# A token-major residual stream with row-tile normalisation, turned back tile by tile for the next stage

## The edit

- The residual stream is token-major: `yr` holds five tiles of tokens (four of 128, one of 64) with the 1024 channels along the row. The down projections and output projections keep a tile of tokens as the stationary operand and move 512 channels of weights; for the 64-token tile two of the three products share one matmul.
- A norm is per row: VectorE alone takes the statistics, centres, scales, and applies gain and bias, which are loaded as rows spread over the partitions. The norm matmuls and `keep_clock` are gone.
- For the next stage each tile is turned by eight PE transposes, and split from PSUM by ScalarE (`x_high`) and VectorE (`x_low`). The tiles go in the order 0, 1, 2, 4, 3; the turns of 0, 1 and 2 stand among the last down matmuls. `lead` turns 4 and 3 and then runs the first two weight blocks.
- The even mixer's input projection and the gate columns use split fp32r products. At the start the weight loads no longer wait for the input, the tables are loaded later, and at the end rows are written without a turn.

```diff
-        yT = sb("yT", [P, DK, T])
+        yr = sb("yr", [P, TT + 1, DM])
...
+        def turned(i):
+
+            if i == 3:
+                return psum[:, 2048:4096].rearrange("p (a u) -> p a u", a=2)[:, :, 512:].rearrange("p a (k t) -> p a k t", t=P)
+            o, t = {0: (3072, P), 1: (512, P), 2: (3072, P), TT: (512, TS)}[i]
+            return psum[:, o:o + DK * t].rearrange("p (a k t) -> p a k t", a=2, t=t)
...
+        def tile_bank(i, p):
+
+            z = i + 1 if p == 1 else 4 + i if i < TT else 0
+            return psum[:, z * 512:(z + 1) * 512]
...
-            act.dma_start(cst[:, P:], cdram[:, P:]).then_inc(consts_in, 16)
-            act.dma_start(lng[:, :, :], ln_g.rearrange("l i (k p) -> p (l i) k", p=P)).then_inc(ln_in, 16)
-            act.dma_start(lnb[:, :, :], ln_b.rearrange("l i (k p) -> p (l i) k", p=P)).then_inc(ln_in, 16)
...
+            def x_high(x, i):
+
+                b = x * (TT + 1) + ORDER.index(i)
+                act.wait_ge(xt_psum, b + 1)
+                xs = x_hi[:, :, tok(i)].rearrange("p (a k) t -> p a k t", a=2)
+                for a in range(2) if i == 3 else [slice(0, 2)]:
+                    ins = act.activation(xs[:, a], turned(i)[:, a], ACT.Copy)
+                ins.then_inc(xh_ready, 1)
...
+                if early:
+                    high_lead(after, 0)
+                    high_lead(after, 1)
+                root(0)
+                root(1)
                 if after is not None:
-                    high_next(0)
-                act.wait_ge(var_ready, ln + 1)
-                act.activation(tok[:, 2, :], tok[:, 2, :], ACT.Sqrt).then_inc(std_ready, 1)
+                    x_high(x, 0)
+                root(2)
                 if after is not None:
-                    high_next(1)
-                if ln == 1:
-                    act.wait_ge(out_done, 3 * 16)
-                for m in range(DK):
-                    act.wait_ge(norm_ready, b + m + 1)
-                    g, c = lng[:, ln, m:m + 1], lnb[:, ln, m:m + 1]
-                    if after is not None:
-                        act.activation(x_hi[:, m, :], yT[:, m, :], ACT.Identity, bias=c, scale=g).then_inc(x_high, 1)
-                    act.activation(yT[:, m, :], yT[:, m, :], ACT.Identity, bias=c, scale=g)\
-                        .then_inc(x_ready if after is None else x_full, 1)
+                    x_high(x, 1)
+                if after is not None and not early:
+                    high_lead(after, 0)
+                root(4)
+                if after is not None:
+                    x_high(x, 2)
+                    if not early:
+                        high_lead(after, 1)
+                root(3)
+                if after is not None:
+                    x_high(x, 4)
+                    x_high(x, 3)
...
+            def x_low(x, i):
+
+                dve.wait_ge(xh_ready, x * (TT + 1) + ORDER.index(i) + 1)
+                xs = [t[:, :, tok(i)].rearrange("p (a k) t -> p a k t", a=2) for t in (x_lo, x_hi)]
+                for a in range(2) if i == 3 else [slice(0, 2)]:
+                    ins = dve.tensor_tensor(xs[0][:, a], turned(i)[:, a], xs[1][:, a].bitcast(F32), ALU.subtract)
+                ins.then_inc(xl_ready, 1)
...
+            def tile_stats(name, c, p, i, scale, order=range(TT + 1)):
+
+                tile_add(name, c, p, i, scale, order)
+                dve.wait_ge(tile_free, 5 * (DOWN_OF[name] + c) + list(order).index(i) + 1)
+                step(dve.bn_stats(nstat[0:rows(i), i, p, :], res(i, p)))
+
+            def norm(ln, name, c, x, scale=None):
+
+
+                def main(i):
+
+                    n = rows(i)
+                    tile_stats(name, c, 1, i, scale, ORDER)
+                    dve.bn_aggr(nrm[0:n, i, 0:2], nstat[0:n, i, :, :]).then_inc(var_ready, 1)
+                    dve.wait_ge(var_ready, ln * (TT + 1) + ORDER.index(i) + 1)
+                    step(dve.scalar_tensor_tensor(res(i), res(i), nrm[0:n, i, 0:1], gain[0:n], ALU.subtract, ALU.mult))
+                    dve.wait_ge(std_ready, ln * (TT + 1) + ORDER.index(i) + 1)
+                    step(dve.reciprocal(nrm[0:n, i, 3:4], nrm[0:n, i, 2:3]))
+                    dve.scalar_tensor_tensor(res(i), res(i), nrm[0:n, i, 3:4], bias[0:n], ALU.mult, ALU.add)\
+                        .then_inc(z_norm, 1)
+                dve.wait_ge(gb_in, 2 * 16 * (ln + 1))
+                for at, i in enumerate(ORDER):
+                    main(i)
+                    if x is not None and at > 0:
+                        x_low(x, ORDER[at - 1])
+                if x is not None:
+                    x_low(x, ORDER[TT])
...
-                def keep_clock(n):
-
-                    for i in range(n):
-                        pe.matmul(bank(3, P), ident, ident, start=True, stop=True)
...
+            def turn_tile(x, i):
+
+                b = x * (TT + 1)
+                if x == 0:
+                    pe.wait_ge(x_in[i], 16)
+                else:
+                    pe.wait_ge(z_norm, (x - 1) * (TT + 1) + ORDER.index(i) + 1)
+                if i == 2:
+                    pe.wait_ge(xl_ready, b + 1)
+                elif i == TT:
+                    pe.wait_ge(xl_ready, b + 2)
+                elif i == 3:
+                    pe.wait_ge(xl_ready, b + 3)
+                for k in range(DK):
+                    last = pe.transpose(turned(i)[:, k // 4, k % 4, :], res(i)[:, k * P:(k + 1) * P], ident[0:rows(i), 0:rows(i)])
+                last.then_inc(xt_psum, 1)
+
+            def lead(F, x, each=None, freed=0):
+
+                b = x * (TT + 1)
+                turn_tile(x, TT)
+                turn_tile(x, 3)
+                pe.wait_ge(tile_free, freed)
+                pe.wait_ge(xh_ready, b + 5)
+                pe.wait_ge(xl_ready, b + 3)
+                for u in range(2):
+                    hi, lo = by_two(F + u)
+                    pe.wait_ge(hi_ready, F + u + 1)
+                    if u == 0:
+                        pe.wait_ge(xl_ready, b + 4)
+                    else:
+                        pe.wait_ge(xl_ready, b + 5)
+                    for o in range(2):
+                        for k in range(DK):
+                            split(halves(2 * u + o), hi[:, k, o, :], x_hi[:, k, :], k == 0, False)
+                    pe.wait_ge(lo_ready, F + u + 1)
+                    for o in range(2):
+                        for k in range(DK):
+                            split(halves(2 * u + o), lo[:, k, o, :], x_hi[:, k, :], False, False)
+                    pe.wait_ge(xl_ready, b + 5)
+                    for o in range(2):
+                        for k in range(DK):
+                            last = split(halves(2 * u + o), hi[:, k, o, :], x_lo[:, k, :], False, k == DK - 1)
+                        if each is not None:
+                            last.then_inc(each, 1)
+                    if each is None:
+                        last.then_inc(blk_done, 1)
...
-                    def down(m, u):
-
-                        pe.wait_ge(lo_ready, m + (F0 + FH + 1))
-                        pe.wait_ge(gu_free, c0 + FH + 1)
-                        pe.wait_ge(y_sum, m + (y0 - 1))
...
+                    def tile_rows(p, u, i):
+
+                        hi, lo = by_rows(F0 + FH + p * DN + u)
+                        out = tile_bank(i, p)
...
                             n = P if h == 0 or k < FH - 1 else FL
-                            if k == FH - 1:
-                                pe.wait_ge(h_ready, c0 + FH + 1)
-                            last = split3(halves(2 + u % 2), hi[0:n, k, :], lo[0:n, k, :], h_hi[0:n, k, :], h_lo[0:n, k, :],
-                                          k == 0, k == FH - 1)
-                        last.then_inc(blk_done, 1)
-
...
-                norm_sums(ln)
-
-            def out_projection(ln, n0, src):
-
-                for i in range(4):
-                    n = n0 + i
-                    v = ring[:, n % RING, :].rearrange("p (k n) -> p k n", k=DK)
-                    pe.wait_ge(ring_full[n % RING], full_at(n))
-                    for c in range(2):
-                        m = 2 * i + c
-                        pe.wait_ge(y_sum, Y_BASE[ln] + m + 1)
-                        for k in range(DK):
-                            last = split(halves(2 + c), v[:, k, c * P:(c + 1) * P], src[:, k, :], k == 0, k == DK - 1)
-                        last.then_inc(y_ready, 1)
-                    pe.wait_ge(y_ready, MIX.index(ln) * DK + m + 1)
-                    pe.sem_inc(blk_done, 1)
-                norm_sums(ln)
+                            a, first, end = h_hi[0:n, k, tok(i)], k == 0, k == FH - 1
+                            if i < TT:
+                                pe.matmul(out, a, hi[0:n, kk, :], start=first, stop=False)
+                                pe.matmul(out, a, lo[0:n, kk, :], start=False, stop=False)
+                                last = pe.matmul(out, h_lo[0:n, k, tok(i)], hi[0:n, kk, :], start=False, stop=end)
```

(165 more changed lines are left out.)

713 lines of the change are left out of this document (276 added, 437 removed).

## The computation

```python
D_MODEL, SEQ, DEC_BATCH, DEC_SEQ, D_FF = 1024, 512, 8, 8, 2752

def layer_norm(x, g, b):
    mu = jnp.mean(x, -1, keepdims=True)
    var = jnp.mean(jnp.square(x - mu), -1, keepdims=True)
    return (x - mu) * lax.rsqrt(var + LN_EPS) * g + b

def swiglu(x, w_in, w_out):
    gate, up = jnp.split(x @ w_in, 2, axis=-1)
    return (jax.nn.silu(gate) * up) @ w_out

for layer in range(2):
    x = layer_norm(DN_ALPHA * x + 0.5 * swiglu(x, w_ffn_in[layer, 0], w_ffn_out[layer, 0]), ln_g[layer, 0], ln_b[layer, 0])
    y = mixer(layer, x)        # even: x @ w_in_even, pooling and gMLP, @ w_out_even; odd: x @ w_in_odd, attention, @ w_out_odd
    x = layer_norm(DN_ALPHA * x + y, ln_g[layer, 1], ln_b[layer, 1])
    x = layer_norm(DN_ALPHA * x + 0.5 * swiglu(x, w_ffn_in[layer, 1], w_ffn_out[layer, 1]), ln_g[layer, 2], ln_b[layer, 2])
```

## The kernel as it stood

| | |
|---|---|
| median of 3 runs | 3246.24 us (3245.65 to 3249.65) |
| the profiled execution's span | 3236.3 us |
| PE busy | 3071.3 us, 95%, 23756 matmul records |
| PE weight load busy | 2809.4 us, 87% |
| DVE, ACT, POOL busy | 1244.0, 971.0, 929.8 us |
| chain that ended last | PE 84%, DVE 7%, issue 3%, DMA 3%, ACT 2% |
| DMA moved | 329.32 MB, mean 102 GB/s |

### Its profile

How to read it: one execution, slowest core, us unless ns; L and a number is a source line. 1 busy time by engine, 2 the same in 40 slices (tenths; PEclk the granted TensorE clock), 3 DMA queues, 4 the chain that set the end, 5 groups by cost and what they waited for, 6 DMA issues and landing times.

```text
span 3236.3 us, 55753 instructions
## 1 busy us (share of the span) xinstructions
PE 3071.3 (95%) x23756; PEld 2809.4 (87%) x23756; DVE 1244.0 (38%) x2515; ACT 971.0 (30%) x1564; POOL 929.8 (29%) x487
## 2 busy tenths in 40 slices
PE   6999999899999999999999799999999988999997
PEld 6999997689999999999899547888878866899997
DVE  3111242431112512114202567777777752311125
ACT  1211120031112311112311554555555551321212
POOL 2333320024343243343432442111111110233331
PEclk9999999999999999999997799999999999999998
DMA  7223221122322232324224102555555572223320
GB/s 151 66 84 92 58 90 54 54 78 66 96 80 67 74 87 63 104 58 95 66 72 155 56 1 96 192 216 192 195 209 208 208 201 72 74 68 89 84 68 29
DMA packets 365906, 329.32 MB, mean 102 GB/s; under 512 B 60469, under 2 KB 345397, under 8 KB 347920
## 3 DMA queue, kind: packets, MB, share of 16 engines
q1 hardware_dynamic: 322264, 180.59, 20.2%
q0 software_dynamic: 21216, 139.89, 12.2%
q10 hardware_dynamic: 22240, 6.17, 0.9%
HBM read 320.39 MB, written 14.58 MB: 104 GB/s over the span
## 4 chain that ended last, share of the span: by engine, by line
PE 84%; DVE 7%; issue 3%; DMA 3%; ACT 2%; POOL 1%; DVEq 0%; POOLq 0%; ACTq 0%
PE psum L1795 57%; PE psum L2077 3%; PE psum L2044 3%; PE psum L2079 3%; PE psum L2078 3%; PE psum L2265 2%; DMA big<-in_cache_l_slc_kv,idx 2%; PE psum L2245 2%; PE psum L2157 1%; PE psum L2179 1%; DVE w_room L1565 1%; PE psum L2128 1%; PE psum L2307 1%; DVE ch_lo L1406 1%; PE psum L1789 1%
## 5 line engine op out<-in xcount | busy, mean ns | idle before, releaser
L651 POOL TENSOR_TENSOR w_sp<-ring,w_sp 128x2048 fp32r<-128x2048 f32 (+2 forms) x162 | 678.4, 4188 | 1335.5 <-ACT w_sp L843 1055.6
L1795 PE MATMUL psum<-x_hi,w_sp 128*128 128x288 f32 x5888 | 1027.1, 297 | 30.8 <-POOL w_sp L651 15.9
L1795 PEld LDWEIGHTS psum<-x_hi,w_sp 128*128 128x128 f32 x5888 | 868.5, 190 | 38.4 <-ACT x_hi L928 11.0
L1795 PE MATMUL psum<-x_lo,w_sp 128*128 128x288 f32 x2944 | 621.5, 296 | 0.0
L1795 PE MATMUL psum<-h_hi,w_sp 128*128 128x288 f32 (+1 forms) x2816 | 502.0, 298 | 0.0
L1795 PEld LDWEIGHTS psum<-x_lo,w_sp 128*128 128x128 f32 x2944 | 472.1, 189 | 0.0
L1795 PEld LDWEIGHTS psum<-h_hi,w_sp 128*128 128x128 f32 (+1 forms) x2816 | 416.5, 188 | 10.5 <-issue 10.1
L843 ACT ACTIVATE w_sp<-ring 128x2048 fp32r<-128x2048 f32 (+1 forms) x162 | 275.5, 1701 | 445.4 <-PE psum L1795 406.7
L1246 DVE TENSOR_TENSOR h_hi<-act_tmp,psum 128x576 f32 (+1 forms) x88 | 66.4, 754 | 870.4 <-ACT act_tmp L882 870.4
L2077 PE MATMUL psum<-ch_hi,w_hi 128*128 128x256 f32 (+1 forms) x1056 | 322.8, 306 | 6.1 <-DVE ch_lo L1406 6.1
L882 ACT ACTIVATE act_tmp<-psum 128x576 f32<-128x576 f32 x88 | 57.3, 651 | 861.3 <-PE psum L1795 861.3
(11 more groups left out here) (276 smaller groups left out, 3402.1 us busy)
## 6 DMA issues: line engine op xcount, KB each, us to landing
ring<-in_w_ffn_in SPq DMA_DIRECT2D x168, 512.0 KB
ring<-in_w_ffn_out SPq DMA_DIRECT2D x32, 640.0 KB
ring<-in_w_ffn_out SPq DMA_DIRECT2D x32, 384.0 KB
ring<-in_w_ffn_out SPq DMA_DIRECT2D x32, 320.0 KB
extras<-in_cache_l_win_kv SPq DMA_DIRECT2D x8, 1024.0 KB, 6.4
out<-in_cache_l_win_kv SPq DMA_DIRECT2D x1, 8064.0 KB
ring<-in_w_in_even SPq DMA_DIRECT2D x6, 1024.0 KB
ring<-in_w_in_odd SPq DMA_DIRECT2D x6, 1024.0 KB
```

Source lines behind the costliest of these rows:

```text
L651: pool.tensor_tensor(w_sp[:, u % 2, 1, 0:w], ring[:, slot, 0:w], w_sp[:, u % 2, 0, 0:w].bitcast(F32), ALU.subtract).then_inc(lo_ready, 1)
L1795: last = pe.matmul(out[:, c], lhsT, rhs[:, c * TH:(c + 1) * TH], start=start, stop=stop)
```

## A guess before measuring

PE was taken to bound the kernel wherever the change acts, except in six norm gaps, at the start and at the end. The terms -6 +12 -20 -20 +15 -20 -22 = -61 us gave 3185 us, range 3155 to 3215.

## Timing with the edit

New time over old: 0.9959, so close to no change.

| | before | after |
|---|---|---|
| median | 3246.24 us (3245.65 to 3249.65, 5 runs) | 3232.94 us (3230.41 to 3237.85, 5 runs) |
| ratio | | 0.9959, interval 0.9946 to 0.9971 |
| profiled execution's span | 3236.3 us | 3233.6 us |
| PE busy | 3071.3 us, 95% | 3013.9 us, 93%, 21525 matmul records |
| PE weight load busy | 2809.4 us | 2599.9 us |

The change made the kernel 13 us faster. The forecast was 61 us faster, 3185 us, with a range that ends at 3215 us.

A forecast was written before the change was run, and what follows sets the result against it.

The forecast's parts named there:

- 1.2 us for its low part ... 11 us until all five tiles are turned: Norms: VectorE needs 4.3 us a tile plus 1.2 for its low part, trailing the last down matmul by some 11 us.
- 9 forecast: Norms: PE idles about 9 us in each of five without filler.
- 3.5 more each were forecast: The two stretches of output projection, norm and next gate and up: +3.5 us each; the output projections alone lose 12 us.
- 20 us won: Even input projection as three fp32r products: channel-major part 64 to 52 us, v part 35 to 27, 20 us won.
- The odd entry, counted as nothing: Last down half of f2, norm and odd input, to the first prompt scores: 0 us difference.
- 6 us won: Down projections: a half goes from 71.0 to 70.2 us with 512-column matmuls of 0.228 us, 6 us won over eight halves.
- The start and the tail: Start: PE reaches block 1 some 20 us sooner; end: 35 us after the last down matmul become about 13, 22 won.
- Clock: Norms: after an idle stretch the granted clock is 0.77 for 14 us, 3 us lost.
- The slower rival: 512-column matmul at 0.239 us (+27 us), PE idle 20 us in each of five norm gaps: 3287 us; chance of slower 0.04.

## Review

### Why the prediction was wrong

**The main cause of the measured outcome.** The kernel became 13 us faster and not 61: the change took 43 us from the two ends of the kernel (start 21.5, tail 21.6) and gave most of it back to four new waits in the middle: VectorE held up by GpSimd in three norms, a stall behind the first two weight blocks of each mixer, VectorE's late start in the even mixer, and the turning of the gate rows. The first was the largest. With GpSimd's low parts of the next stage's first two weight blocks held back until VectorE had done all five tiles, and nothing else changed, the kernel fell from 3232.9 to 3212.2 us; with the mixers' entries mended too to 3197.0; with the gate rows turned ahead of the bias matmuls besides to 3189.2 us, 4 us from the forecast of 3185 us. (In the last two the gates use the high part of x alone; the last step is shown by the trace, 10 us, while the two times' intervals overlap.) So the forecast lacked the waits that the change brought. That the mended kernel comes so near the forecast is partly luck: in its trace the even mixer's stretch is 6.7 us shorter than before, not 20, and the down projections are longer, while the output projections' stretches and the entry of the attention are together 9 us shorter where 7 us more were forecast.

**The norm, step that failed: "1.2 us for its low part ... 11 us until all five tiles are turned".** The forecast let VectorE trail the last down matmul by 11 us, with each of its operations at its time alone, 4.3 us for a tile. It was 17.1 us, and 11.1 with GpSimd held back: the chain was priced rightly but for what runs beside it. On full tiles centring and scaling take 1.28 us each. On the half tile (64 tokens) they took 2.94 and 5.60 us in each of the three norms that follow a feed-forward stage with another stage behind it, because GpSimd was then splitting the next stage's weights (4.5 us a block). The old kernel let GpSimd split one block after the norm's variance and the rest only after the norm (behind f0 it had none to split); the change drops these waits. TensorE idled 13.0 us in each of these norms, 7.0 with GpSimd held back (9 forecast), and the time from f1's last gate and up matmul to the end of f2's first gate and up was 238.5 us (232.5 before; 232.6 with GpSimd held back). In the norm behind the even mixer, where GpSimd did nothing, the half tile took 1.28 and 1.27 us. The operations held up have two full-width operands in SBUF; those that read PSUM kept 0.68 us beside a running GpSimd. The Trainium skill, page "SBUF — State Buffer", section "SBUF: two separate sides", states that a VectorE operation with two SBUF inputs and a GpSimd operation that reads SBUF take a shared pair of ports in turn, as a lock held for a whole instruction; the trace agrees, as the 5.60 us are GpSimd's 4.50 and about 1.1 of its own. The two norms behind an output projection came out better than forecast: their stretches took 2.2 and 4.4 us less than before, where 3.5 more each were forecast.

**The even mixer, step that failed: "20 us won".** The forecast priced the even input projection by TensorE's time alone. The shorter products were real (the channel-major part 56.0 us for 67.3, the v part 27.6 for 34.8), but the stretch up to the output projection grew by 11 us. Of this 6 us are the norm's conflict and 2 the longer down half of f0. The rest comes from two things that the forecast left out. First, the two leading blocks reported their end together, so the third block's split began late and TensorE stood still for 6.7 us. Second, the stage ends with VectorE's 34 us over the five tiles of v, which start when the first tile is complete; a v projection that runs one weight block over all tiles completes it 16.7 us after its start instead of 7.1. TensorE then waited 23.4 us for VectorE (7.3 before). With tile after tile and each block reported by itself the output projection began 11.9 us earlier, and TensorE's wait fell to 12.5 us.

**The odd entry, counted as nothing.** The way from f2's last gate and up to the attention's first prompt scores grew by 19.4 us. Of this 6 are the norm's conflict, 2 the longer down half, and 6.7 the stall behind the leading blocks, which was gone with each block reported by itself. 10 came from the gates: as rows they had to be turned, behind 64 unrelated matmuls (the compression's bias), and ScalarE's copies of them stood ahead of its next weight split. Turning them first brought the gap from the bias matmuls to the prompt scores from 38.1 to 27.8 us (27.7 before). The gate product itself became some 4 us shorter, which is why these parts sum to more than the whole. A late release of the split parts' room was not the cause: with the gates computed straight from the loaded weights TensorE's wait for the attention's first products stayed at 9.5 us.

**The down projection, step that failed: "6 us won".** The time of a 512-column matmul, 0.228 us, was right: the first half took 70.24 us (70.56 before; 70.2 forecast). The second, where the last hidden tile has 64 rows, took 74.3 us (73.4 before) and began 1.1 us late, behind the low part of its first block. Over the eight halves that makes some 7 us lost where 6 won were forecast. The forecast took the second half at the first half's time.

**The start and the tail, right in size.** They gave 21.5 and 21.6 us for 20 and 22. But the reason given for the start, weights no longer behind the input and the tables, was at best half of it: before the change ScalarE stood idle twice while it issued small loads: until 22.3 us, the last 16.8 of them for one load of the norm tables, and then 25.6 us behind those of the page table, which the forecast did not name. With the page table alone put back on its queue the kernel took 3243.7 us instead of 3232.9. With both groups put back it took 3259.6 us, more than the old kernel, as ScalarE now also takes x out of PSUM before TensorE can turn its next tiles. No run makes the weights wait for the input again, so what that part gave is not shown.

**Clock and rival.** TensorE did drop to the 1.2 GHz level when it idled in the norms, and the first matmuls behind a gap ran at it (in f0's norm the granted clock was 0.56 over 18 us, and the 2.4 GHz level came back 4.5 us after the next stage's first product), as forecast. The slower rival was partly what happened, with 13 us of idle time for its 20 in three norms and 4.0 in the two behind the mixers, but without the dearer 512-column matmul.

Open: the attention took 9.5 us more in the trace of the changed kernel than in that of before, and no run isolates this; the timed runs differ by 10 us more than the traces, so that much of it may be scatter. The 7 us of idle time that each of the three norms keeps, TensorE waiting until all five tiles are turned, were not taken apart.

### What to carry to other kernels

When work moves to an engine, look at who shares something with it at that moment: an order that looked like mere tuning, GpSimd waiting for the norm, was worth 20.7 us here. Saved TensorE time counts only if the next engine in line can start earlier, so order a projection to complete its first tile soon and release each buffer by itself. Keep small, scattered loads off the queue of an engine that has compute to do.

### What the runs showed of the hardware

- A VectorE operation over 1024 columns with two operands in SBUF took up to 5.60 us for 1.28 beside a GpSimd subtraction of 4.50 us; an addition over 512 columns with one operand in PSUM took 0.68 us beside GpSimd and 0.67 without it.
- Of two loads of 6144 single elements each, issued one behind the other, the first took 0.46 us to issue and the second held ScalarE's queue for 16.8 us before the change and 20.8 us when put back; 13 to 15 loads of 512 single elements each (the page table) held it for 24 us. The Trainium skill, page "DMA: Bandwidth & Descriptors", section "Rules for kernel authors", states that a non-contiguous last dimension becomes one descriptor per element; the traces fit this, as the page table's 16 loads, 8192 elements in all, brought 8320 packets more to ScalarE's queue (9776 for 1456), and show that the issuing engine pays for it.
- A 512-column fp32r matmul took 0.228 us where 288 columns took 0.134. At a change between 128 and 64 rows of the stationary operand two matmuls in turn took 0.28 to 0.34 us; 19 such changes make 3.7 of the 4.0 us by which f3's second down half is longer than the first.
